# Expert weight units of two row tiles by 1024 columns in a mixture-of-experts decoder kernel

### What is the reference?

```python
def clamped_swiglu_expert(xb, w1, b1, w2, b2):
    hgu = xb @ w1 + b1                       # w1: 1024 x 2048, gate half and up half
    g, u = jnp.split(hgu, 2, axis=-1)
    g = jnp.minimum(g, SWIGLU_LIMIT)
    u = jnp.clip(u, -SWIGLU_LIMIT, SWIGLU_LIMIT)
    return ((u + 1.0) * (g * jax.nn.sigmoid(SWIGLU_ALPHA * g))) @ w2 + b2   # w2: 1024 x 1024
...
    y = lax.map(run_block, (x_blocks, block_e)).reshape(n_slots, d)
    y = y * slot_w[:, None].astype(y.dtype)
    out = jnp.zeros((n_tok + 1, d), y.dtype).at[slot_tok].add(y)[:n_tok]
```

### Which lines change?

Units 0 to 3 (the gate half of w1) and units 8 to 11 (w2) become two row tiles by 1024 columns, so that one row of a transfer is 4 KB long instead of 2 KB; the gate half now comes first and both of its chunks are complete with unit 3. The up half keeps four row tiles by 512 columns in units 4 to 7, two for each chunk. The bias tile has four places and is loaded for all four chunks one pass ahead. g_sb and th hold both chunks. VectorE's and ScalarE's work on the gate chunks moves to their steps 4 and 5, that on the up chunks to 6 and 8; the first hidden transpose stands after unit 6, and the first output chunk is written behind the last unit.

```diff
-        b1s = sb("b1s", [P, 2, BANK], f32, held)
+        b1s = sb("b1s", [P, 4, BANK], f32, held)
...
-        g_sb = sb("g_sb", [P, 2, BANK], f32, back)
+        g_sb = sb("g_sb", [P, 2, 2, BANK], f32, back)
...
-        th = sb("th", [P, 2, BANK], f32, back)
+        th = sb("th", [P, 2, 2, BANK], f32, back)
...
+        def main_bank(nb, ch, blk):
+
+            if nb == 1:
+                return bk[(0, 2, 1, 3)[ch]]
+            return bk[2 * (ch % 2) + blk]
...
+        UNIT_AT = {w: n + 1 for n, w in enumerate((0, 1, 2, 4, 6, 8, 9, 10))}
+        is_wide = lambda v: v % 12 < 4 or v % 12 >= 8
...
             def w_unit(e, v):
...
+                w = (w1 if v < 8 else w2)[0, ds(e, 1)].rearrange("a (k p) n -> p (a k) n", p=P)
+                if is_wide(v):
+                    j = v % 4
+                    dst = (rawA if v % 6 < 3 else rawB)[:, v % 3, :].rearrange("p (k n) -> p k n", n=2 * BANK)
+                    src = w[:, 2 * j:2 * j + 2, 0:2 * BANK]
                 else:
-                    ch, h = (v - 8) % 2, (v - 8) // 2
-                    col = ch * BANK
-                    w = w2[0, ds(e, 1)]
-                src = w.rearrange("a (k p) n -> p (a k) n", p=P)[:, KU * h:KU * h + KU, col:col + BANK]
+                    c, h = (v - 4) // 2, v % 2
+                    src = w[:, KU * h:KU * h + KU, FF + BANK * c:FF + BANK * c + BANK]
...
-                                if w in (7, 9):
-                                    ch = (w - 3) // 2
-                                    eng.wait_ge(e_t, 8 * p + 2 * (ch - 2) + 2)
-                                    b1_chunk(ex, ch)
-                                if w in (11, 13):
-                                    ch = (w - 11) // 2
-                                    eng.wait_ge(e_t, 8 * p + 2 * (ch + 2) + 2)
+                                if w in (13, 14, 15, 17):
+                                    ch = (13, 14, 15, 17).index(w)
+                                    eng.wait_ge(e_t, 8 * p + 2 * ch + 2)
                                     b1_chunk(en, ch)
...
# on ScalarE
-                    if v in (2, 6):
+                        for n in {4: (0, 1), 6: (2,), 8: (3,)}[v]:
+                            fold_up(p, n, 2 * (n % 2) + 1, e_main, 8 * p + 2 * n + 2)
+                    if v == 4:
                         hi(p, v + 3)
...
+                        for c in range(2):
+                            for blk in blocks:
+                                n = rows_of(blk)
+                                act.wait_ge(e_g, 4 * p + at(c, blk))
+                                A(th[0:n, blk, c, :], g_sb[0:n, blk, c, :], ACT.Tanh, scale=ALPHA / 2).then_inc(e_th, inc)
                         continue
...
                     if v == 11:
-                        y_out(p, 0, nb)
...
                     hi(p, v + 3)
+                y_out(p, 0, nb)
                 y_out(p, 1, nb)
...
# on VectorE
+                    if v == 4:
+                        for c in range(2):
+                            for blk in blocks:
+                                bias(c, blk)
+                                g = g_sb[0:rows_of(blk), blk, c, :]
+                                V.tensor_scalar(g, g, LIMIT, None, ALU.min).then_inc(e_g, inc)
+                    if v == 5:
+                        for c in range(2):
+                            for blk in blocks:
+                                n = rows_of(blk)
+                                dve.wait_ge(e_th, 4 * p + at(c, blk))
+                                V.scalar_tensor_tensor(g_sb[0:n, blk, c, :], th[0:n, blk, c, :], 1.0, g_sb[0:n, blk, c, :],
+                                                       ALU.add, ALU.mult).then_inc(e_gs, inc)
+                    if v in (6, 8):
+                        i = (v - 6) // 2
...
+                            bias(2 + i, blk)
...
                     if v == 11:
-                        if nb == 2:
-                            y_sum(0)
...
                 if nb == 2:
+                    y_sum(0)
                     y_sum(1)
...
# on TensorE
-                        if v < 8:
-                            ch, h = v // 2, v % 2
-                            if h == 0 and ch < 2:
-                                pe.wait_ge(e_y, 4 * p + 2 * ch + 2)
-                            elif h == 0:
-                                pe.wait_ge(e_t, 8 * p + at(ch - 2, blk))
-                            end = products(v, blk, xTh, xTl, xTb, ch, KU * h, h == 1)
...
+                    if v < 4:
+                        for c in range(2):
+                            if v == 0:
+                                pe.wait_ge(e_y, 4 * p + 2 * c + 2)
+                            for blk in range(nb):
+                                end = products(v, main_bank(nb, c, blk)[:, :], blk, xTh, xTl, xTb, 2 * v, 2, 2 * BANK,
+                                               BANK * c, v == 3)
...
+                    elif v < 8:
+                        c, h = (v - 4) // 2, v % 2
+                        for blk in range(nb):
+                            if h == 0:
+                                pe.wait_ge(e_t, 8 * p + at(c, blk))
+                            end = products(v, main_bank(nb, 2 + c, blk)[:, :], blk, xTh, xTl, xTb, KU * h, KU, BANK, 0, h == 1)
...
+                    else:
+                        for c in range(2):
+                            for blk in range(nb):
+                                if v == 8:
+                                    pe.wait_ge(e_t, 8 * p + at(2 * nb - 2 + c, blk))
+                                if c == 0 and v in (8, 10):
+                                    pe.wait_ge(e_htl, 4 * p + at((v - 8) // 2, blk))
+                                end = products(v, bk[2 * c + blk][:, :], blk, HTh, HTl, HTb, 2 * (v - 8), 2, 2 * BANK,
+                                               BANK * c, v == 11)
...
-                    if v == 5:
+                    if v == 6:
                         hidden_transpose(0)
```

More of the change, by code:

```diff
@@ L554, in w_unit @@
                 dst = (rawA if v % 6 < 3 else rawB)[:, v % 3, :].rearrange("p (k n) -> p k n", n=BANK)
-                if v < 8:
-                    ch, h = v // 2, v % 2
-                    col = (ch % 2) * FF + (ch // 2) * BANK
-                    w = w1[0, ds(e, 1)]
-                else:
-                    ch, h = (v - 8) % 2, (v - 8) // 2
-                    col = ch * BANK
-                    w = w2[0, ds(e, 1)]
-                src = w.rearrange("a (k p) n -> p (a k) n", p=P)[:, KU * h:KU * h + KU, col:col + BANK]
+                w = (w1 if v < 8 else w2)[0, ds(e, 1)].rearrange("a (k p) n -> p (a k) n", p=P)
[3 more added lines that the diff above has]
+                    src = w[:, 2 * j:2 * j + 2, 0:2 * BANK]
+                else:
+                    c, h = (v - 4) // 2, v % 2
+                    src = w[:, KU * h:KU * h + KU, FF + BANK * c:FF + BANK * c + BANK]
                 eng.dma_start(dst, src).then_inc(e_raw[v % 6], 16)
             def b1_chunk(e, ch):
-                col = (ch % 2) * FF + (ch // 2) * BANK
-                eng.dma_start(b1s[:, ch % 2, :], b1[0, ds(e, 1), col:col + BANK].to_broadcast([P, BANK]))\
+                col = ch * BANK
+                eng.dma_start(b1s[:, ch, :], b1[0, ds(e, 1), col:col + BANK].to_broadcast([P, BANK]))\
                    .then_inc(e_b1[ch % 2], 16)
@@ L575, in _ @@
                 w_unit(0, v)
-            for ch in range(2):
+            for ch in range(4):
                 b1_chunk(0, ch)
@@ L1003, in hi @@
                 w = v - 4
[L1004 to L1009, removed]
+                if w in UNIT_AT:
+                    act.wait_ge(e_unit, 8 * p + UNIT_AT[w])
                 elif w >= 0:
@@ L1068, in body @@
                 for v in range(12):
-                    if nb == 2 and v in (2, 4, 6, 8):
-                        n = v // 2 - 1
-                        fold_up(p, n, 2 * (n % 2) + 1, e_main, 8 * p + 2 * n + 2)
-                    if v in (2, 6):
+                    if nb == 2 and v in (4, 6, 8):
+                        for n in {4: (0, 1), 6: (2,), 8: (3,)}[v]:
+                            fold_up(p, n, 2 * (n % 2) + 1, e_main, 8 * p + 2 * n + 2)
+                    if v == 4:
                         hi(p, v + 3)
[L1074 to L1078, removed]
+                        for c in range(2):
[3 more added lines that the diff above has]
+                                A(th[0:n, blk, c, :], g_sb[0:n, blk, c, :], ACT.Tanh, scale=ALPHA / 2).then_inc(e_th, inc)
                         continue
@@ L1538, in bias @@
                 def bias(ch, blk):
-                    dst = (u_sb if ch % 2 else g_sb)[0:rows_of(blk), blk, :]
+                    n = rows_of(blk)
+                    dst = g_sb[0:n, blk, ch, :] if ch < 2 else u_sb[0:n, blk, :]
                     if blk == 0:
@@ L1543, in bias @@
                         dve.wait_ge(e_b1[ch % 2], 32 * p + 16 * (ch // 2 + 1))
```

(40 more changed lines are left out.)

### What did one profiled run look like?

How to read it: one execution, slowest core, us unless ns; L and a number is a source line. 1 busy time by engine, 2 the same in 40 slices (tenths; PEclk the granted TensorE clock), 3 DMA queues, 4 the chain that set the end, 5 groups by cost and what they waited for, 6 DMA issues and landing times. The chain is left out here.

```text
span 2586.8 us, 32795 instructions
## 1 busy us (share of the span) xinstructions
PE 2231.9 (86%) x9500; PEld 1712.6 (66%) x9501; DVE 1803.9 (70%) x1745; ACT 1294.2 (50%) x1220; POOL 467.9 (18%) x365
## 2 busy tenths in 40 slices
PE   5988796976598989899899989989988989999980
PEld 2655355764376867687678778768867777788760
DVE  4553314445297778778887888788788787878785
ACT  2334313122265565555655555655565555655662
POOL 1000000003411231212211311221131131111313
PEclk8998897975599999999999999999999999999995
DMA  8221231345398898987997997999799897977997
GB/s 260 83 68 49 80 98 50 116 138 200 116 313 289 277 295 293 305 271 233 347 292 261 289 313 239 318 334 300 257 294 310 287 324 252 312 254 256 311 350 269
DMA packets 320766, 627.73 MB, mean 243 GB/s; under 512 B 26214, under 2 KB 37478, under 8 KB 320730
## 3 DMA queue, kind: packets, MB, share of 16 engines
q1 hardware_dynamic: 302890, 576.03, 63.5%
q0 software_dynamic: 15520, 47.01, 9.6%
q10 hardware_dynamic: 2320, 4.21, 0.4%
HBM read 586.10 MB, written 41.09 MB: 242 GB/s over the span
## 5 line engine op out<-in xcount | busy, mean ns | idle before, releaser
L1505 DVE TENSOR_TENSOR wlo<-rawA,whi 128x2048 fp32r<-128x2048 f32 x219 | 500.5, 2288 | 162.7 <-ACT whi L1013 161.7
L1505 DVE TENSOR_TENSOR wlo<-rawB,whi 128x2048 fp32r<-128x2048 f32 x216 | 491.7, 2286 | 149.3 <-ACT whi L1013 149.3
L1013 ACT ACTIVATE whi<-rawA 128x2048 fp32r<-128x2048 f32 x219 | 417.9, 1913 | 203.0 <-DMA rawA<-in_expert_w_dram 103.9
L1927 PE MATMUL bank<-whi,xTh 128*128 128x512 f32 x1152 | 461.4, 401 | 25.8 <-DVE wlo L1505 21.8
L1013 ACT ACTIVATE whi<-rawB 128x2048 fp32r<-128x2048 f32 x216 | 408.5, 1910 | 124.2 <-ACTq L1067 44.1
L1929 PE MATMUL bank<-whi,xTl 128*128 128x512 f32 x1152 | 455.6, 395 | 0.0
L1928 PE MATMUL bank<-wlo,xTh 128*128 128x512 f32 x1152 | 455.1, 395 | 0.0
L428 POOL DMA_INDIRECT acc_d<-y_sb,idx_s x52 | 98.6, 1895 | 1330.3 <-ACT y_sb L1108 1244.5
L1927 PE MATMUL bank<-whi,HTh 128*128 128x512 f32 x576 | 249.0, 432 | 88.6 <-DVE HTl L1591 88.6
L1927 PEld LDWEIGHTS bank<-whi,xTh 128*128 128x128 f32 x1152 | 217.0, 188 | 86.2 <-DVE wlo L1505 17.9
L1929 PEld LDWEIGHTS bank<-whi,xTl 128*128 128x128 f32 x1152 | 217.3, 189 | 51.3
(11 more groups left out here) (278 smaller groups left out, 3261.9 us busy)
## 6 DMA issues: line engine op xcount, KB each, us to landing
rawA<-in_expert_w_dram SPq DMA_DIRECT2D x219, 1024.0 KB, 8.4
rawB<-in_expert_w_dram SPq DMA_DIRECT2D x219, 1024.0 KB, 10.2
b1s<-in_expert_b_dram SPq DMA_DIRECT2D x146, 256.0 KB, 4.9
rawA<-in_w_ada_dram SPq DMA_DIRECT2D x24, 1024.0 KB, 5.5
h_d<-T SPq DMA_DIRECT2D x9, 512.0 KB, 2.9
rawA<-in_w_in_dram SPq DMA_DIRECT2D x8, 512.0 KB, 5.9
rawA<-in_w_out_dram SPq DMA_DIRECT2D x4, 1024.0 KB, 5.4
T<-in_x_dram SPq DMA_DIRECT2D x16, 256.0 KB, 2.8
```

Of the source, the lines that this page charges most:

```text
L1013: A(unit_hi(v), src, ACT.Copy).then_inc(e_hi, 1)
L1505: V.tensor_tensor(unit_lo(v), (rawA if v % 6 < 3 else rawB)[:, v % 3, :], unit_hi(v).bitcast(f32), ALU.subtract).then_inc(e_lo, 1)
L1927: mm(dst, ah[:, k0 + k, :], wh, start=first, stop=False)
```

### How fast was the old version?

| | |
|---|---|
| median of 3 runs | 2594.24 us (2592.13 to 2598.91) |
| profiled execution | 2588.83 us, span 2586.8 us |
| TensorE busy | 2231.9 us (86%) |
| VectorE busy | 1803.9 us (70%) |
| ScalarE busy | 1294.2 us (50%) |
| GpSimd busy | 467.9 us (18%) |
| DMA moved | 627.73 MB in 320766 packets, mean 243 GB/s |

### What happened to the run time?

Change in run time: +1.5%.

The changed kernel takes 2632.68 us (median of 4 runs, 2631.57 to 2634.81); beside it the kernel before took 2593.41 us. The ratio is 1.0148, 95% interval 1.0131 to 1.0166: slower by 1.5%.

A forecast was written before the change was run, and what follows sets the result against it. Weights were taken to bound successive one-block passes, while TensorE was fully busy in two-block passes. 2594 - 35 (rows) + 74 (stalls) = 2633 us, taken as 2628 because part of the stalls should be hidden; range 2570 to 2665.

The forecast's parts named there:

- a loss of 74 us from the new order of work: Expert stage, 16 two-block passes: three stalls of TensorE, together 4.6 us a pass, cost 74 us.
- 2.5 us for the hidden chunk: Two-block passes, first hidden transpose after unit 6: VectorE needs 21.3 us, TensorE 18.3 and 0.5, so TensorE stalls 2.5 us.
- 0.5 us for the bias: Two-block passes: the gate bias now stands directly before unit 4, stalling TensorE 0.5 us.
- 1.6 us for the outputs: Two-block passes: first output chunk is evicted behind the last unit and the next pass waits at once, about 1.6 us.
- The uninterrupted run of VectorE: Two-block passes, behind unit 6's remainder: gate bias and clamp, remainders, tanh products and up half take 16.9 us.
- Its start: Two-block passes: VectorE's run begins 4.4 us after unit 2 ended, for rounding 1.9 and remainder 2.3.
- TensorE's side: Two-block passes: before the hidden transpose TensorE needs four units, 18.3 us, and the first transposes, 0.5.
- The term of the rows: One-block passes: 4 KB rows, seven per cent on two thirds of the bytes, save 1.9 us each, about 35 us over 18.
- bound by the weights: One-block passes following one another, about 35 us of products: DMA share 1.03, TensorE busy 13.84 of 20 us.
- the new waits would fill idle time there: One-block passes: the same waits as in two-block passes fall into TensorE's idle time; no cost was added for them.

### Why was the prediction right in its outcome and wrong in one of its terms?

The forecast was 2628 us, slower; 2632.68 us were measured. It was made up of a gain of 35 us from the 4 KB rows and a loss of 74 us from the new order of work in passes with two token blocks. The loss was there and was the reason, at about 60 us. The gain from the rows was not there, and a gain of 15 to 18 us in passes with one block came from elsewhere. The two misses of size cancelled in large part, so that the forecast came within 5 us is luck.

**The main cause.** The kernel is slower because in the new order of work TensorE waits for VectorE and ScalarE in passes with two token blocks, where it hardly waited before. With the new order and the old 2 KB rows the kernel took 2634.49 us, as long as the changed kernel (2632.68 us), each kind of pass within 0.05 us; so the rows have no part in it. The sixteen two-block passes became longer by 58 us in all (60 us counted from TensorE's first product to that of the next pass), and TensorE's idle time in them rose from 1.4 to 51.4 us. In one of them the trace shows 1.68 us for the output banks of the pass ahead, 0.36 us for the gate bias and 1.48 us for the first hidden chunk, 3.52 us together. When half of the tanh products was moved out of VectorE's run ahead of the hidden chunk, 1.2 us of work, the wait fell from 1.46 to 0.26 us, the pass by 1.2 us and the kernel to 2615.25 us.

**The waits were named rightly, their sizes less so.** The prediction had 2.5 us for the hidden chunk, 0.5 us for the bias and 1.6 us for the outputs, 4.6 us for a pass. Measured were 1.48, 0.36 and, as a mean, 2.1 us (33.2 us over 16 passes), 3.9 us. The uninterrupted run of VectorE was forecast as 16.9 us and took 16.7 us. Its start was put 4.4 us after unit 2, though the two terms given for that, 1.9 and 2.3 us, add up to 4.2; the trace has 4.2 us from the start of the rounding (1182.32 us) to the start of the run. TensorE's side was too short: it was put at 18.3 us for four units (0.2285 us for a product), where the trace shows 0.234 us, 18.7 us for the 80 products; and the wait for the bias lies ahead of the same transposes and delays TensorE as well, so it had to be taken off the later wait and not only added beside it. With these the wait comes to about 1.3 us (4.2 + 16.7 against 18.7 + 0.5 + 0.36); 1.48 us were measured.

**The term of the rows was wrong.** The step that failed is the reading of two DMA rates as those of 4 KB and 2 KB rows: 412 GB/s in the final stage, with loads of 4 KB rows only, against 379 GB/s in a 20 us stretch of the expert stage. (The two differ by 8.7%, where the prediction said seven per cent, and the gathered token rows are 4 KB long too.) The two stretches differ in more than their rows. In a stretch with hardly anything but weights on the queues the kernel before moved 389 GB/s with 2 KB rows, and with 4 KB rows in the old order it was 384 GB/s. With the long rows alone the kernel took 2587.32 us beside 2592.02 us, ratio 0.9983 (0.9972 to 0.9994): 4 to 5 us, not 35. The Trainium skill, "DMA: Bandwidth & Descriptors", section "Specifications", sets 512 B as the least size for line rate; by that both row lengths are long enough, and the trace agrees (389 against 384 GB/s).

**One-block passes: the loads were issued late.** The prediction called these passes bound by the weights. The rate does not bind them: 12 units of 1 MB at 389 GB/s would be an estimated 32 us of a pass of 44 us. It also said that the new waits would fill idle time there, and that held: a wait of 2.5 to 4.2 us for the gate bias is in the trace, and still a one-block pass behind another one became shorter, 43.97 to 42.17 us. The rows are not the reason, since with 2 KB rows in the new order it is 42.17 us too. What the traces show is when the loads are issued. SyncE issues the weights and the bias chunks from one list, in order. In the kernel before the bias tile had two places, so SyncE waited for VectorE to have used a bias chunk, and every weight unit behind it in the list waited with it. SyncE's waits from 732 to 2540 us (for whom, us in total, times, longest), first the kernel before (L568 loads a bias chunk, L564 a weight unit), then the changed one (L572 loads a weight unit):

```profile
SPq L568 <- DVE g_sb L1544: 386.6, 38, 18.0
SPq L568 <- DVE g_sb L1549: 341.4, 32, 20.2
SPq L568 <- DVE u_sb L1549: 266.9, 32, 9.1
SPq L564 <- DVE wlo L1505: 175.6, 98, 3.8
SPq L568 <- DVE u_sb L1544: 175.5, 38, 4.9
```

```profile
SPq L572 <- DVE wlo L1505: 1372.3, 392, 11.5
```

So a transfer was not issued when the remainder of the unit six before was made: in the kernel before it came 6.3 us after the end of that remainder (mean of 432; over 1 us in 328 cases), in the changed one, with four places loaded a pass ahead, 0.4 us after it (over 1 us in 9). ScalarE's waits for weights were 118 us over the stage before; the changed kernel shows none, and 1.8 us with 2 KB rows. With the long rows in the old order, and the old bias tile, they were 122 us and the loads were as late (6.3 us). In the old order VectorE makes the low part of the first hidden chunk behind the remainder of unit 9, which was late with the transfer of that unit, and TensorE waited with it (88.0 us in all, up to 8.2 us at a time). That the bias tile, and not the order of work, gives the gain is what the traces point to; no run has the one without the other.

Nor does the bias wait that a one-block pass shows set its length. Without that wait the kernel took 2620.05 us, 13 us less than the changed kernel, while the wait fell by 61 us and that for the hidden chunk rose by 57 us. Both are delivered by VectorE, from one list of work in its order; that this list sets the pace of these passes is argued from there.

**Another queue in the same stretch.** From 952 to 967 us the engines were just as busy but moved 254 GB/s before and 274 GB/s with the long rows, with 45 and 39% of their time taken by queue 0, the indirect transfers that GpSimd issues (in that stretch the gathers of token rows), for 1.3 MB. The Trainium skill, "DMA: Bandwidth & Descriptors", section "Queues, rings and completion order", says that each DMA engine takes turns between the queues it has work for, packet by packet. The rows show both queues served in this stretch; the turns themselves they do not show. Whether these transfers make TensorE wait was not tried.

**Repairs of the output wait.** Moving only the first output chunk ahead of the next rounding gave 2662.81 us, moving both gave 2644.05 us; both are slower than 2632.68 us. In the second the wait for the outputs fell from 33.2 to 11.9 us and the two-block passes got 20.8 us shorter, but the bias wait rose from 67.1 to 85.9 us and the one-block passes got 29.4 us longer. TensorE's idle time over both kinds rose by only 1.4 us; some 8 of the 11 us lost are an estimate of what the lower clock took, 218 products at a pitch of 0.43 us instead of 178 in the changed kernel.

### What carries over to other kernels?

Before a load is given longer rows, compare the rate with short and long rows in stretches where nothing else is on the queues; here 389 and 384 GB/s said that nothing was to be had. Before a stretch is called bound by its transfers, compare the issue of each load with the moment when its place came free: here one list held both the weights and the bias chunks, and a wait for a bias place made the weights behind it late, by a mean of 6.3 us. If a layout makes two results complete at once, count what each engine must then do in one run before the next thing that TensorE needs, and take earlier waits on the same chain off the later ones. A wait that a trace shows is worth its length only if the engine that ends it has no further work that the waiting engine needs next.

### What did the runs show of the hardware?

In this kernel TensorE ran at half clock for some microseconds around or after a wait of about 2.5 us. In the changed kernel, in a one-block pass, the wait ahead of 968.13 us was 2.49 us; the timeline of TensorE and the windows (us, busy us and records of each engine, granted clock, DMA share, GB/s) show the products' pitch going from 0.23 to 0.43 us and back:

```profile
968.13 0.50 PE L1925 MATMUL bank<-whi,xTh 128*128 128x512 f32 x1 [2.49 <-DVE g_sb L1545]
...
970.05 0.63 PE L1925 MATMUL bank<-whi,xTh 128*128 128x512 f32 x1
970.47 0.63 PE L1926 MATMUL bank<-wlo,xTh 128*128 128x512 f32 x1
...
972.58 0.39 PE L1925 MATMUL bank<-whi,xTh 128*128 128x512 f32 x1
972.82 0.40 PE L1926 MATMUL bank<-wlo,xTh 128*128 128x512 f32 x1
```

```profile
968.00:970.00 2.00, 1.87 (x6) 1.53 (x7) 1.79 (x5) 0.80 (x2) 0.00 (x0) 0.78 0.76 143
970.00:972.00 2.00, 2.00 (x6) 1.57 (x5) 2.00 (x2) 0.47 (x1) 1.89 (x2) 0.50 0.92 244
972.00:974.00 2.00, 2.00 (x9) 1.55 (x9) 1.15 (x2) 1.16 (x1) 0.59 (x1) 0.86 1.04 303
```

The granted clock of 0.50 is 1.2 GHz, the lower of the two levels; it came about 1 us after the engine had taken up work again, and while it lasted the engine worked without a gap. In the kernel before the clock was 0.50 from 972 to 982 us, around a wait of 7.57 us. In the two-block passes of both kernels, whose waits stay at 1.5 us or less in the changed one, the clock did not fall. "TensorE: Matmul & The Clock Gate" of the Trainium skill, section "What's actually happening", says that the clock has these two levels and goes by how busy the engine has been; the rows agree. Over the pass the lower clock adds about 1.6 us here (eight products at 0.43 instead of 0.23 us), which the prediction had not counted. It is no cost of the change, though: the mean granted clock of the profiled execution was 0.923 before and 0.926 after.
